# One product for both parts of h in the up projection of an encoder layer, with the two sums joined on VectorE

## The chip, the cores and the metric

The kernel runs on the 8 cores of one Trainium2 chip. Each core computes 256 of the 2048 token rows and exchanges nothing with the others. The metric is the device time in microseconds of the slowest core. TensorE (PE) multiplies; a product's stationary operand is loaded by a weight load (PEld), which overlaps the products before it. VectorE (DVE) and ScalarE (ACT) do the elementwise work, GpSimd (POOL) a few reciprocal roots, and SyncE (SP) issues the DMAs.

## What is computed

The reference is one encoder layer in float32, 1024 wide: two kinds of attention, an output projection, and a feed-forward block of width 4096. The change lies in the first half of the last step.

```python
h = rmsnorm(x, g_pre_mix);  p = h @ w_in          # [q_A|k_A|v_A|q_B|k_B|v_B]
A = global attention;  B = attention in a band of 128
x = x + rmsnorm(concat(A, B) @ w_o, g_post_mix)
h = rmsnorm(x, g_pre_ffn)
u = relu(h @ w_ffn_up)                            # 256 rows a core, 1024 -> 4096
f = (u * u) @ w_ffn_down                          # 4096 -> 1024
x = x + rmsnorm(f, g_post_ffn)
```

## The kernel before

TensorE takes its operands in a rounded form of float32 (fp32r in the rows). To keep float32's precision, each operand is split into a high part (the rounded value, made by ScalarE) and a low part (what is left, a subtraction on VectorE), and each product is made of three: high by high, high by low, low by high. `three_passes` (lines 107 to 110) issues these three, so that lines 108, 109 and 110 stand for the three products of every projection, and one has to go by operands and shapes to tell the stages apart. Both parts of h lie in `h_t[:, e, kk, row]`: e is 0 for high and 1 for low, kk is one of 8 blocks of 128 of the 1024 inputs, and row is one of the core's 256 rows. For a given kk the two parts are two runs of 256 numbers, 2048 numbers apart.

The feed-forward block walks a list of 64 steps (`STREAM`): up(0), up(1), up(2), down(0), up(3), down(1) and so on, each with one 512 KB piece of weights. A weight piece is loaded by SyncE into one of four raw buffers, ScalarE writes its high part into one of 8 ring slots (`high`, line 215), and VectorE its low part (`low`, line 228), five steps ahead of its use. An up step makes a tile of 128 of the 4096 hidden numbers for 256 rows: for each kk three products with the weights stationary and h moving, into one half of a bank of PSUM (`up`, line 1512). PSUM has 8 banks of 512 numbers; four of them hold hidden tiles in turn, four hold the outputs z. A down step takes 12 products of 512 columns, with the activation stationary (`down`).

Between the two, ScalarE takes the tile from PSUM with Relu (line 1464) and squares it into the rounded high part (line 1467); VectorE squares the same values in float32 (line 1484) and subtracts the high part for the low part (line 1487). The instructions of each engine run in the order in which the kernel lists them. On VectorE, in a step with an up tile, the low part of the weights five steps ahead stands first and the two activation instructions after it; on ScalarE the high part of the weights stands first, and the two activation instructions after it.

The first three up tiles are done by rows (`up_rows`, line 1520), since h comes one row tile of 128 rows after the other. TensorE's order there is: the output projection of the second row tile; `up_rows` of tiles 0 and 1 for the first rows; the transposes of the second rows' h (line 1390, four and four); `up_rows` of tile 2 for the first rows; `up_rows` of tiles 0, 1 and 2 for the second rows; then down(0), up(3), down(1) and on. These half tiles have 24 products of 128 columns each. The transposes wait for VectorE, which makes that h from the output projection (lines 1326, 1332 and 1335); behind them ScalarE and VectorE split h into its parts (lines 1308 and 1355).

The last three down steps are taken together, one output bank after the other: three down tiles per bank, so that the last activation tile is needed six products after the last up tile. Squares, a root and a scaling of each output bank follow, and the result is stored.

Of the kernel before, what the change touches and what calls it, by code (L numbers as in the profile page):

```python
# [16 lines left out]
ACT = mybir.ActivationFunctionType  # L17
ALU = mybir.AluOpType
# [10 lines left out]
KT = D // P  # L29
OWN = SEQ // CORES  # L30
# [67 lines left out]
def at_least(eng, sem, value):  # L98
    if value > 0:
        eng.wait_ge(sem, value)  # L100
# [6 lines left out]
def three_passes(nc, out, stat_hi, stat_lo, mov_hi, mov_lo, first, last):  # L107
    nc.tensor.matmul(out, stat_hi, mov_hi, start=first, stop=False)  # L108
    nc.tensor.matmul(out, stat_hi, mov_lo, start=False, stop=False)  # L109
    return nc.tensor.matmul(out, stat_lo, mov_hi, start=False, stop=last)  # L110
# [1310 lines left out]
def feed_forward(nc, a, out, k):  # L1421

    ring, ps, h_t, act_t, act_f, act_s, x1, rows, g_rows = (k[name] for name in ("ring", "ps", "h_t", "act_t", "act_f", "act_s", "x1", "xn", "g_rows"))
    ss, var, rstd, half = k["m_ss"], k["m_var"], k["m_rstd"], k["half"]
    high, low = k["pieces"][1:3]
    s = k["sem"]
    up_done, act_made, act_hi_made, act_lo_made, down_done = s("f_up_done"), s("f_act_made"), s("f_act_hi_made"), s("f_act_lo_made"), s("f_down_done")
    tile_done, squared, var_made, rstd_made, out_made, out_stored = (s(f"f_{x}") for x in ("tile_done", "squared", "var_made", "rstd_made", "out_made", "out_stored"))
    lo_made = k["lo_made"]
    AHEAD = 5  # L1430
    ROWS_AT = (12, 16)
    AS = 4
    UB = 4
    LAST = DOWN_LAG + 1
    BY_ROWS = 3
    HALVES = D // NB
    STEPS = len(STREAM)

    def product(m):
        return ps[:, 4 + (m + 2) % UB, 0:OWN]  # L1440

    def half_of(c):
        return slice(c * NB, (c + 1) * NB)

    def z(t, c):
        return ps[:, HALVES * t + c]

    def on_sync(sp):
        for t in range(OT):
            for c in range(HALVES):  # L1450
                sp.wait_ge(out_made, HALVES * t + c + 1)
                sp.dma_start(out[t][:, half_of(c)], rows[:, t, half_of(c)]).then_inc(out_stored, 16)
        sp.wait_ge(out_stored, 16 * OT * HALVES)

    def on_gpsimd(pool):
        for t in range(OT):
            pool.wait_ge(var_made, t + 1)
            nc.gpsimd.tensor_tensor(rstd[:, 2, t:t + 1], var[:, 2, t:t + 1], half[:, 0:1], ALU.pow).then_inc(rstd_made, 1)  # L1458

    def on_scalar(act, square_rows):  # L1460
        def activate(m):
            act.wait_ge(up_done, m + 1)
            at_least(act, act_lo_made, m - 2)
            nc.scalar.activation(act_f[:, m % 3], product(m), ACT.Relu).then_inc(act_made, 1)  # L1464
            act.drain()
            at_least(act, down_done, m - AS + 1)
            nc.scalar.activation(act_t[:, m % AS, 0], act_f[:, m % 3], ACT.Square).then_inc(act_hi_made, 1)

        for j, (kind, m) in enumerate(STREAM):
            if j + AHEAD < STEPS:  # L1470
                high(act, F_FIRST + j + AHEAD)
            if kind == "up":
                activate(m)
            if j in ROWS_AT:
                square_rows(act, ROWS_AT.index(j))
        for t in range(OT):
            for c in range(HALVES):
                act.wait_ge(tile_done, HALVES * t + c + 1)
                nc.scalar.activation(rows[:, t, half_of(c)], z(t, c), ACT.Square, accum_out=ss[:, 2, t, c:c + 1]).then_inc(squared, 1)

    def on_vector(dve, scaled_eps):
        def act_low(m):
            dve.wait_ge(act_made, m + 1)
            nc.vector.tensor_tensor(act_s[:, m % 3], act_f[:, m % 3], act_f[:, m % 3], ALU.mult)  # L1484
            dve.wait_ge(act_hi_made, m + 1)
            nc.vector.drain()
            nc.vector.tensor_tensor(act_t[:, m % AS, 1], act_s[:, m % 3], act_t[:, m % AS, 0].bitcast(F32), ALU.subtract).then_inc(act_lo_made, 1)  # L1487

        for j, (kind, m) in enumerate(STREAM):
            if j + AHEAD < STEPS:  # L1490
                low(dve, F_FIRST + j + AHEAD)
            if kind == "up":
                act_low(m)
            if j - 2 in ROWS_AT:
                scaled_eps(dve, ROWS_AT.index(j - 2))
        for t in range(OT):
            for c in range(HALVES):
                dve.wait_ge(squared, HALVES * t + c + 1)
                if c == 0:
                    nc.vector.tensor_scalar(var[:, 2, t:t + 1], ss[:, 2, t, 0:1], 1.0 / D, var[:, 1, t:t + 1], ALU.mult, ALU.add)  # L1500
                else:
                    dve.drain()
                    nc.vector.scalar_tensor_tensor(out=var[:, 2, t:t + 1], in0=ss[:, 2, t, 1:2], scalar=1.0 / D, in1=var[:, 2, t:t + 1],  # L1503
                                                   op0=ALU.mult, op1=ALU.add).then_inc(var_made, 1)
                nc.vector.tensor_tensor(rows[:, t, half_of(c)], z(t, c), g_rows[:, 2, half_of(c)], ALU.mult)
            dve.drain()
            dve.wait_ge(rstd_made, t + 1)
            for c in range(HALVES):
                nc.vector.scalar_tensor_tensor(out=rows[:, t, half_of(c)], in0=rows[:, t, half_of(c)], scalar=rstd[:, 2, t:t + 1],
                                               in1=x1[:, t, half_of(c)], op0=ALU.mult, op1=ALU.add).then_inc(out_made, 1)  # L1510

    def up(pe, j, m):
        slot = slot_of(F_FIRST + j)
        pe.wait_ge(lo_made, F_FIRST + j + 1)
        at_least(pe, act_made, m - UB + 1)
        for kk in range(KT):
            w = slice(kk * P, (kk + 1) * P)
            last = three_passes(nc, product(m), ring[:, slot, 0, w], ring[:, slot, 1, w], h_t[:, 0, kk], h_t[:, 1, kk], kk == 0, kk == KT - 1)
        last.then_inc(up_done, 1)

    def up_rows(pe, m, t):

        slot, rows_ = slot_of(F_FIRST + m), slice(t * P, (t + 1) * P)
        pe.wait_ge(lo_made, F_FIRST + m + 1)
        for kk in range(KT):
            if m == 0 and kk % (KT // 2) == 0:
                pe.wait_ge(k["h_lo_made"], HALVES * t + kk // (KT // 2) + 1)
            w = slice(kk * P, (kk + 1) * P)
            last = three_passes(nc, product(m)[:, rows_], ring[:, slot, 0, w], ring[:, slot, 1, w], h_t[:, 0, kk, rows_], h_t[:, 1, kk, rows_],
                                kk == 0, kk == KT - 1)  # L1530
        if t == OT - 1:
            last.then_inc(up_done, 1)

    def down(pe, m, t, c):
        j = STREAM.index(("down", m))
        slot = slot_of(F_FIRST + j)
        pe.wait_ge(lo_made, F_FIRST + j + 1)
        pe.wait_ge(act_lo_made, m + 1)
        rows_, w = slice(t * P, (t + 1) * P), half_of(c)
        last = three_passes(nc, z(t, c), act_t[:, m % AS, 0, rows_], act_t[:, m % AS, 1, rows_], ring[:, slot, 0, w], ring[:, slot, 1, w],  # L1540
                            m == 0, m == FF_TILES - 1)
        if m == FF_TILES - 1:
            last.then_inc(tile_done, 1)
        elif m < FF_TILES - LAST and t == OT - 1 and c == HALVES - 1:
            last.then_inc(down_done, 1)

    def on_tensor(pe):
        for m in range(BY_ROWS):
            up_rows(pe, m, OT - 1)
        for j, (kind, m) in enumerate(STREAM):  # L1550
            if kind == "up":
                if m >= BY_ROWS:
                    up(pe, j, m)
            elif m < FF_TILES - LAST:
                for t in range(OT):
                    for c in range(HALVES):
                        down(pe, m, t, c)
        for t in range(OT):
            for c in range(HALVES):
                for m in range(FF_TILES - LAST, FF_TILES):  # L1560
                    down(pe, m, t, c)

    k["up_done"], k["down_done"] = up_done, down_done
    return dict(sync=on_sync, gpsimd=on_gpsimd, scalar=on_scalar, vector=on_vector, tensor=on_tensor, up_rows=up_rows, ahead=AHEAD)


# [279 lines left out]
```

## Time and profile before

| what | value |
|---|---|
| median of three runs shown | 463.11 us (463.03 to 508.67) |
| the profiled execution's own time | 462.81 us |
| span of its slowest core (core 4) | 460.9 us |
| spans of its 8 cores | 456.2 to 460.9 us |
| busy: PE, DVE, ACT, POOL | 428.0, 310.9, 263.6, 110.4 us |
| mean granted clock of TensorE on core 4 | 0.979 |

The span is the time from the first to the last instruction of the slowest core; the execution's own time is 1.9 us longer. Busy time of TensorE includes the tails of products, which overlap the next product, so that the distance from one start to the next is what a product takes. Clock is the share of TensorE's full clock that was granted.

### The profile page before, as it was taken

Reading aid. Unit: us, or ns where it says so; the run is one execution under the profiler, and the core shown is the slowest. Engines: PE = TensorE matmul, PEld = TensorE weight load, DVE = VectorE, ACT = ScalarE, POOL = GpSimd, SP = SyncE. Lnnn points to the kernel's source line nnn. Section 1 sums busy time; section 2 is a strip of 40 time slices with the busy share of each in tenths; the row PEclk is TensorE's granted clock in tenths of the full one; section 3 lists DMA queues with packets and bytes.
Section 4 is the critical chain, followed back from the end, with each engine's and each line's share of the span. In section 5 each row is a group of like instructions: output and inputs, shape, how many; then the busy total and the mean of one; then the engine's idle time right before and its main releaser. Section 6 shows DMA issues by size and latency. Waiting matters only on the chain.

```text
span 460.9 us, 6678 instructions; the slowest of 8 cores (456.2 to 460.9 us)
## 1 busy us (share of the span) xinstructions
PE 428.0 (93%) x2458; PEld 367.8 (80%) x2458; DVE 310.9 (67%) x463; ACT 263.6 (57%) x409; POOL 110.4 (24%) x86
## 2 busy tenths in 40 slices
PE   2989799997796999999999999999999999999995
PEld 1767589987685777777878899999999999999983
DVE  3489788888987598986546776556655555555525
ACT  4484568755556688787773445445544444444412
POOL 4015212322146386967750000000000000000000
PEclk9998999999889799999999999999999999999999
DMA  7988877983200005000009347655556565555202
GB/s 208 317 251 238 256 216 237 301 192 139 93 1 2 0 0 184 0 0 2 1 2 290 126 148 219 212 186 176 178 205 197 178 205 177 199 184 186 91 0 92
DMA packets 21614, 67.84 MB, mean 147 GB/s; under 512 B 4644, under 2 KB 6309, under 8 KB 20558
## 3 DMA queue, kind: packets, MB, share of 16 engines
q1 hardware_dynamic: 21488, 67.35, 46.4%
q8 instruction: 20, 0.33, 0.3%
q10 hardware_dynamic: 94, 0.07, 0.1%
q14 instruction: 12, 0.10, 0.1%
HBM read 66.33 MB, written 1.06 MB: 146 GB/s over the span
## 4 chain that ended last, share of the span: by engine, by line
PE 68%; DVE 11%; DMA 7%; ACT 6%; issue 3%; POOL 2%; DVEq 1%; SPq 1%; POOLq 0%; ACTq 0%
PE ps L108 16%; PE ps L109 15%; PE ps L110 15%; DMA sb_raw<-in_x_chunks 4%; PE ps L1137 3%; PE ps L1138 3%; PE ps L1198 3%; PE ps L1188 3%; DMA sb_raw<-in_w_in 2%; PE ps L1120 2%; DVE sb_kt L231 1%; PE ps L902 1%; POOL sb_head_rstd L396 1%; DMA sb_q_b<-sb_g_row_max 1%; ACT sb_ring L215 1%
## 5 line engine op out<-in xcount | busy, mean ns | idle before, releaser
L228 DVE TENSOR_TENSOR sb_ring<-sb_raw,sb_ring 128x1024 fp32r<-128x1024 f32 x82 | 96.9, 1221 | 18.0 <-ACT sb_ring L215 17.4
L215 ACT ACTIVATE sb_ring<-sb_raw 128x1024 fp32r<-128x1024 f32 x86 | 86.5, 1051 | 3.9 <-DMA sb_raw<-in_x_chunks 2.9
L108 PE MATMUL ps<-sb_kt,sb_ring 128*128 128x256 f32 (+2 forms) x296 | 85.6, 289 | 0.0
L109 PE MATMUL ps<-sb_kt,sb_ring 128*128 128x256 f32 (+2 forms) x296 | 85.4, 288 | 0.0
L110 PE MATMUL ps<-sb_kt,sb_ring 128*128 128x256 f32 (+2 forms) x296 | 85.1, 288 | 0.0
L1464 ACT ACTIVATE sb_act_f<-ps 128x256 f32<-128x256 f32 x32 | 12.3, 384 | 86.1 <-PE ps L110 86.1
L108 PEld LDWEIGHTS ps<-sb_kt,sb_ring 128*128 128x128 f32 x296 | 56.6, 191 | 2.0
L109 PEld LDWEIGHTS ps<-sb_kt,sb_ring 128*128 128x128 f32 x296 | 56.7, 192 | 2.0
L110 PEld LDWEIGHTS ps<-sb_kt,sb_ring 128*128 128x128 f32 x296 | 56.7, 192 | 0.8
L108 PE MATMUL ps<-sb_ring,sb_act_t 128*128 128x512 f32 x128 | 50.9, 397 | 0.2 <-DVE sb_act_t L1487 0.2
L109 PE MATMUL ps<-sb_ring,sb_act_t 128*128 128x512 f32 x128 | 50.5, 395 | 0.0
L1046 POOL TENSOR_TENSOR sb_arena<-sb_arena,sb_ring 128x1024 f32<-128x1024 f32 x20 | 48.0, 2402 | 9.8 <-ACT sb_ring L1057 7.4
L110 PE MATMUL ps<-sb_ring,sb_act_t 128*128 128x512 f32 x128 | 50.3, 393 | 0.0
L1484 DVE TENSOR_TENSOR sb_act_s<-sb_act_f 128x256 f32<-128x256 f32 x32 | 13.6, 425 | 53.4 <-ACT sb_act_f L1464 53.4
L1147 DVE TENSOR_TENSOR sb_ring<-ps,sb_ring 128x1024 fp32r<-128x1024 f32 x32 | 39.1, 1223 | 13.3 <-ACT ps L1058 12.7
L108 PE MATMUL ps<-sb_ring 128*128 128x256 f32 (+1 forms) x128 | 43.4, 339 | 3.7 <-DVE sb_ring L228 2.1
L1458 POOL TENSOR_TENSOR sb_m_rstd<-sb_m_var,sb_half 128x1 f32<-128x1 f32 x2 | 1.1, 550 | 188.6 <-DVE sb_m_var L1503 188.6
L1057 ACT ACTIVATE sb_ring<-ps 128x1024 fp32r<-128x1024 f32 x32 | 32.9, 1028 | 21.0 <-PE ps L1138 21.0
L109 PE MATMUL ps<-sb_ring 128*128 128x256 f32 (+1 forms) x128 | 42.3, 331 | 0.0
L110 PE MATMUL ps<-sb_ring 128*128 128x256 f32 (+1 forms) x128 | 42.2, 330 | 0.0
L1104 DVE TENSOR_REDUCE sb_part_max<-ps 128x1 f32<-128x1024 f32 x24 | 29.2, 1216 | 5.3 <-PE ps L1120 5.2
L1058 ACT ACTIVATE ps<-ps 128x1024 f32<-128x1024 f32 x32 | 32.6, 1020 | 0.0
(172 smaller groups left out, 854.2 us busy)
## 6 DMA issues: line engine op xcount, KB each, us to landing
sb_raw<-in_w_up SPq DMA_DIRECT2D x32, 512.0 KB, 3.9
sb_raw<-in_w_down SPq DMA_DIRECT2D x32, 512.0 KB, 4.3
sb_raw<-in_x_chunks SPq DMA_DIRECT2D x16, 512.0 KB, 6.4
sb_arena<-in_x_rows SPq DMA_DIRECT2D x8, 1024.0 KB, 8.1
sb_raw<-in_w_in SPq DMA_DIRECT2D x12, 512.0 KB, 6.3
sb_raw<-in_w_o SPq DMA_DIRECT2D x8, 512.0 KB, 7.3
sb_arena<-bias_row SPq DMA_DIRECT2D x1, 1536.0 KB, 10.3
sb_x_own<-in_x_own SPq DMA_DIRECT2D x1, 1024.0 KB, 7.3
```

The costliest lines, as they stand in the source:

```text
L108: nc.tensor.matmul(out, stat_hi, mov_hi, start=first, stop=False)
L109: nc.tensor.matmul(out, stat_hi, mov_lo, start=False, stop=False)
L110: return nc.tensor.matmul(out, stat_lo, mov_hi, start=False, stop=last)
L215: nc.scalar.activation(part(i, 0), as_part(raw[:, i % RAW], i), ACT.Copy).then_inc(hi_made, 1)
L228: nc.vector.tensor_tensor(part(i, 1), as_part(raw[:, i % RAW], i), part(i, 0).bitcast(F32), ALU.subtract).then_inc(lo_made, 1)
L1046: nc.gpsimd.tensor_tensor(p_sum[:, b], first, p_hi[:, (UNITS_A * n + u) % PS].bitcast(F32), ALU.add).then_inc(added, 1)
L1057: nc.scalar.activation(p_hi[:, at % PS], scored(u), ACT.Exp).then_inc(p_hi_ready, 1)
L1058: nc.scalar.activation(scored(u), scored(u), ACT.Exp).then_inc(probs_ready, 1)
L1104: nc.vector.tensor_reduce(part_max[:, n % 2, m // PER, m % PER:m % PER + 1], max_bank(n, m).rearrange("p b c -> p (b c)"), AX, ALU.max).th ...
L1137: nc.tensor.matmul(bank, kt[:, g, 0, keys], q_a[:, n], start=True, stop=False)
L1138: last = nc.tensor.matmul(bank, kt[0:HD + 1, g, 1, keys], q_max[0:HD + 1, n], start=False, stop=True)
L1147: nc.vector.tensor_tensor(low_slot(at), scored(u), p_hi[:, at % PS].bitcast(F32), ALU.subtract).then_inc(p_lo_ready, 1)
```

## The change

The tile of an up step now has 512 numbers in PSUM, a whole bank: one half (e = 0) for the sum of high by high and low by high, the other (e = 1) for high weights by low h. For each kk one product has the weights' high part stationary and both parts of h moving (512 columns for a whole tile, 2 by 128 for a half), and a second one has the weights' low part stationary and h's high part moving (256 or 128 columns). The middle one of the three products is gone.

The two halves are added on VectorE: a copy of half 1 from PSUM, an addition of half 0, and one instruction for Relu and square. ScalarE then only copies the square into its high part. These three VectorE instructions stand in front of the low part of the weights in the order of a step; the subtraction for the activation's low part stays behind it. TensorE may overwrite a bank when the addition is done.

```diff
     def product(m):
-        return ps[:, 4 + (m + 2) % UB, 0:OWN]
+        return ps[:, 4 + (m + 2) % UB].rearrange("p (e c) -> p e c", e=2)
...
         def activate(m):
-            act.wait_ge(up_done, m + 1)
-            at_least(act, act_lo_made, m - 2)
-            nc.scalar.activation(act_f[:, m % 3], product(m), ACT.Relu).then_inc(act_made, 1)
-            act.drain()
+            act.wait_ge(act_made, m + 1)
             at_least(act, down_done, m - AS + 1)
-            nc.scalar.activation(act_t[:, m % AS, 0], act_f[:, m % 3], ACT.Square).then_inc(act_hi_made, 1)
+            nc.scalar.activation(act_t[:, m % AS, 0], act_s[:, m % 3], ACT.Copy).then_inc(act_hi_made, 1)
...
+        def square(m):
+            dve.wait_ge(up_done, m + 1)
+            nc.vector.tensor_copy(act_f[:, m % 3], product(m)[:, 1])
+            dve.drain()
+            nc.vector.tensor_tensor(act_f[:, m % 3], product(m)[:, 0], act_f[:, m % 3], ALU.add).then_inc(summed, 1)
+            dve.drain()
+            at_least(dve, act_hi_made, m - 2)
+            nc.vector.scalar_tensor_tensor(out=act_s[:, m % 3], in0=act_f[:, m % 3], scalar=0.0, in1=act_f[:, m % 3],
+                                           op0=ALU.max, op1=ALU.mult).then_inc(act_made, 1)
         def act_low(m):
-            dve.wait_ge(act_made, m + 1)
-            nc.vector.tensor_tensor(act_s[:, m % 3], act_f[:, m % 3], act_f[:, m % 3], ALU.mult)
             dve.wait_ge(act_hi_made, m + 1)
-            nc.vector.drain()
             nc.vector.tensor_tensor(act_t[:, m % AS, 1], act_s[:, m % 3], act_t[:, m % AS, 0].bitcast(F32), ALU.subtract).then_inc(act_lo_made, 1)
         for j, (kind, m) in enumerate(STREAM):
+            if kind == "up":
+                square(m)
             if j + AHEAD < STEPS:
                 low(dve, F_FIRST + j + AHEAD)
             if kind == "up":
...
     def up(pe, j, m):
-        at_least(pe, act_made, m - UB + 1)
+        at_least(pe, summed, m - UB + 1)
         for kk in range(KT):
             w = slice(kk * P, (kk + 1) * P)
-            last = three_passes(nc, product(m), ring[:, slot, 0, w], ring[:, slot, 1, w], h_t[:, 0, kk], h_t[:, 1, kk], kk == 0, kk == KT - 1)
+            nc.tensor.matmul(product(m), ring[:, slot, 0, w], h_t[:, :, kk], start=kk == 0, stop=False)
+            last = nc.tensor.matmul(product(m)[:, 0], ring[:, slot, 1, w], h_t[:, 0, kk], start=False, stop=kk == KT - 1)
...
     def up_rows(pe, m, t):
-            last = three_passes(nc, product(m)[:, rows_], ring[:, slot, 0, w], ring[:, slot, 1, w], h_t[:, 0, kk, rows_], h_t[:, 1, kk, rows_],
-                                kk == 0, kk == KT - 1)
+            nc.tensor.matmul(product(m)[:, :, rows_], ring[:, slot, 0, w], h_t[:, :, kk, rows_], start=kk == 0, stop=False)
+            last = nc.tensor.matmul(product(m)[:, 0, rows_], ring[:, slot, 1, w], h_t[:, 0, kk, rows_], start=False, stop=kk == KT - 1)
```

## Rows read from the trace of the kernel before

**Rows 1.** The page's busy time of TensorE: busy us, share of the span, instructions.

```profile
PE 428.0 (93%) x2458; PEld 367.8 (80%) x2458; DVE 310.9 (67%) x463; ACT 263.6 (57%) x409; POOL 110.4 (24%) x86
```

**Rows 2.** The chain of waits from 255 us on, shares by line.

```profile
by line: PE ps L108 31.3%; PE ps L109 31.3%; PE ps L110 31.1%; issue 2.0%; PE ps L1390 0.9%; DVE sb_xn L1509 0.4%; ACT sb_xn L1479 0.3%; DVEq L1568 0.3%; POOLq L1568 0.3%; POOL sb_m_rstd L1458 0.3%; DVE sb_act_t L1487 0.2%; ACT sb_act_t L14
```

**Rows 3.** A window: bounds, length, busy of five engines, clock, DMA share, GB/s.

```profile
425.00:445.00 20.00, 20.00 (x129) 18.07 (x128) 10.04 (x13) 8.01 (x12) 0.00 (x0) 1.00 0.22 73
```

**Rows 4.** TensorE in order of time, half tiles: start, us, instruction.

```profile
265.61 0.28 PE L109 MATMUL ps<-sb_kt,sb_ring 128*128 128x128 f32 x1
270.75 0.28 PE L110 MATMUL ps<-sb_kt,sb_ring 128*128 128x128 f32 x1
270.86 1.06 PE L1390 MATMUL ps<-sb_ident,sb_xn 128*128 128x128 f32 x8
...
271.68 0.31 PE L108 MATMUL ps<-sb_kt,sb_ring 128*128 128x128 f32 x1
...
282.43 0.45 PE L108 MATMUL ps<-sb_ring,sb_act_t 128*128 128x512 f32 x1
```

**Rows 5.** TensorE in order: one down step, a whole up tile, the next down.

```profile
440.77 0.40 PE L108 MATMUL ps<-sb_ring,sb_act_t 128*128 128x512 f32 x1
...
443.56 0.28 PE L108 MATMUL ps<-sb_kt,sb_ring 128*128 128x256 f32 x1
...
446.42 0.40 PE L108 MATMUL ps<-sb_ring,sb_act_t 128*128 128x512 f32 x1
```

**Rows 6.** TensorE in order of time, output projection: two products, 28 starts apart.

```profile
252.63 0.39 PE L109 MATMUL ps<-sb_ring,sb_kt 128*128 128x512 f32 x1
...
258.98 0.39 PE L110 MATMUL ps<-sb_ring,sb_kt 128*128 128x512 f32 x1
```

**Rows 7.** TensorE in order of time: 16 products of 65 columns, and what follows.

```profile
240.09 0.41 PE L1212 MATMUL ps<-sb_fold,sb_arena 128*128 128x65 f32 x2
...
241.88 0.48 PE L108 MATMUL ps<-sb_ring,sb_kt 128*128 128x512 f32 x1
```

**Rows 8.** VectorE in order of time, around the second row tile's h.

```profile
268.88 0.74 DVE L1332 SCALAR_TENSOR_TENSOR sb_x<-sb_x,sb_m_rstd,sb_x_own 128x512 f32<-128x512 f32 x1
269.70 0.75 DVE L1335 SCALAR_TENSOR_TENSOR sb_xn<-sb_x,sb_rstd,sb_g_rows 128x512 f32<-128x512 f32 x1
272.15 1.29 DVE L1355 TENSOR_TENSOR sb_kt<-ps,sb_kt 128x512 fp32r<-128x512 f32 x2 [1.70 <-ACT sb_kt L1308]
273.58 3.50 DVE L228 TENSOR_TENSOR sb_ring<-sb_raw,sb_ring 128x1024 fp32r<-128x1024 f32 x3
```

**Rows 9.** ScalarE in order of time, same stretch.

```profile
271.52 1.09 ACT L1308 ACTIVATE sb_kt<-ps 128x512 fp32r<-128x512 f32 x2 [5.08 <-PE ps L1390]
272.49 2.95 ACT L215 ACTIVATE sb_ring<-sb_raw 128x1024 fp32r<-128x1024 f32 x3
```

**Rows 10.** Groups of VectorE by form: busy us, mean ns, idle before.

```profile
L839 DVE TENSOR_TENSOR sb_arena<-ps,sb_rden 128x256 f32<-128x256 f32 x4 | 1.7, 419 | 4.1 <-PE ps L887 4.1
```

**Rows 11.** The last activation tile in order of time: ScalarE, VectorE, TensorE.

```profile
446.62 0.38 ACT L1464 ACTIVATE sb_act_f<-ps 128x256 f32<-128x256 f32 x1 [4.77 <-PE ps L110]
447.08 0.42 ACT L1467 ACTIVATE sb_act_t<-sb_act_f 128x256 fp32r<-128x256 f32 x1
447.60 0.42 DVE L1487 TENSOR_TENSOR sb_act_t<-sb_act_s,sb_act_t 128x256 fp32r<-128x256 f32 x1
448.17 0.47 PE L108 MATMUL ps<-sb_ring,sb_act_t 128*128 128x512 f32 x1 [0.19 <-DVE sb_act_t L1487]
```

**Rows 12.** TensorE's start after two waits [us idle before], and windows behind each.

```profile
35.47 1.69 PE L651 MATMUL ps<-sb_ident,sb_arena 128*128 128x128 f32 x8 [2.48 <-DVE sb_arena L552]
50.47 1.09 PE L651 MATMUL ps<-sb_ident,sb_arena 128*128 128x128 f32 x8 [1.39 <-DVE sb_arena L552]
36.00:39.00 3.00, 3.00 (x11) 2.57 (x10) 3.00 (x5) 2.40 (x4) 0.37 (x1) 0.50 0.59 183
51.00:54.00 3.00, 3.00 (x18) 2.48 (x15) 2.77 (x4) 3.00 (x6) 1.84 (x1) 1.00 0.72 265
```

More of the change, by code:

```diff
@@ L1428, in feed_forward @@
     tile_done, squared, var_made, rstd_made, out_made, out_stored = (s(f"f_{x}") for x in ("tile_done", "squared", "var_made", "rstd_made", "out_made", "out_stored"))
-    lo_made = k["lo_made"]
+    lo_made, summed = k["lo_made"], s("f_summed")
     AHEAD = 5
```

## The prediction

> **What bounds the kernel now.** I read the chain of waits first. From 255 us on it is the three product lines, 31% each, and little else [rows 2]: in the feed-forward block nothing ends a wait but TensorE itself. The page has TensorE busy 93% of the span, in 2458 products [rows 1], but busy time counts the overlapping tails, so I don't use it as a price. The window view has TensorE busy in all of 425 to 445 us, at clock 1.00, while VectorE is busy half of it and ScalarE 40% [rows 3]. So the price of the change is the distance between product starts, read from TensorE's list in order of time.
>
> 128 columns: from the second to the 48th half-tile product 5.14 us for 46 starts, 0.1117 us each [rows 4]. 256 columns: a whole up tile of 24 takes 446.42 - 443.56 = 2.86 us, 0.1192 each [rows 5]. 512 columns: a down step of 12 takes 443.56 - 440.77 = 2.79 us, 0.2325 each [rows 5]. So 256 costs half of 512, but 128 costs nearly as much as 256. Something other than columns sets the price of the short ones: 16 products of 65 columns take 1.79 us, 0.1119 each [rows 7]. Each product here has a weight load of its own, and I take 0.112 us to be that load's pace.
>
> **The change, part by part.**
>
> *Whole tiles.* 29 tiles (3 to 31) of 8 groups: 232 groups. Before, 3 x 0.1192 = 0.3576. After, 0.2325 + 0.1192 = 0.3517, which is 0.0059 less; 232 x 0.0059 = **1.37 us less**. That is nearly nothing, since the same columns go through and only a weight load goes, which was covered. The 512-column product may also take 0.2268, as in the output projection (6.35 us for 28 starts [rows 6]): 2.7 us less. I take 0.2325, from the same stretch and the same DMA load. No row has a product with moving operands in two runs. The lower end is that of two products in contiguous operands, 0.2384: no gain.
>
> *Half tiles.* Three tiles of two halves of 8 groups: 48 groups. Before, 3 x 0.1117 = 0.3351. After, 256 columns in two runs of 128 (0.1192) and 128 columns (0.1117): 0.2309, which is 0.1042 less, 48 x 0.1042 = 5.00 us. Ends: 0.2234 for two bare weight loads (5.4 less), and 0.3351 if the two runs cost two products (nothing). I take 0.2309, since two weight loads instead of three is what the change surely does.
>
> The Trainium skill's TensorE: Matmul & The Clock Gate, section Back-to-back issue gap, gives an isolated gap of N / 2.4 + 2.5 ns, 56 ns at 128 columns. By it the halves would save 0.1 us in all instead of 5.0, and the rows on 128 and 65 columns speak against it here, at 0.112.
>
> *What of the 5.00 reaches the end.* The first two half tiles (16 groups, 1.67 us less) stand before the transposes of the second rows' h, which TensorE reached at 270.86 [rows 4], just behind VectorE's last xn: 269.70 + 0.75 = 270.45 [rows 8]. VectorE's chain there hangs on the output projection and does not move. After: TensorE comes at 269.19, does the first four transposes (0.41, half of 271.68 - 270.86) and waits from 269.60 to 270.60 (270.45 and a hop of 0.15, as from 447.60 + 0.42 to 448.17 [rows 11]). The other four end at about 271.05, where before the next product started at 271.68: 0.63 kept, 1.04 lost. The 32 groups behind it save 3.33 in full, so that down(0) could start at 282.43 - 0.63 - 3.33 = 278.47 [rows 4]: **3.96 us less**.
>
> *Is its operand there by then?* h's parts: ScalarE 271.25 to 271.80, VectorE to 272.45 (halves of 1.09 and 1.29 [rows 8, 9]). Then VectorE makes the low parts of two pieces, behind ScalarE's first high part at 272.8 (0.98 each), 1.17 each, to 275.2. The first tile's sums are done at about 274.9, so its new work starts at 275.2: copy 0.42, addition 0.42, Relu and square 0.45, two gaps of 0.08. A PSUM operation of 256 columns is 0.419 [rows 10]; the gap is 268.88 + 0.74 to 269.70 [rows 8]; the last lies between 0.42 (two tensors, 256 columns [rows 11]) and 0.75 (the same form at 512 [rows 8]), near the former, and I take 0.45. That ends at 276.65; the low part of a piece (ScalarE's copy beside it) at 277.82; the subtraction 0.42 later, at 278.24, and 278.39 with the hop. The margin is 0.08 us, so I cost it at nothing; if it fails, down(0) is late by as much, 1 us if every gap is 0.3.
>
> *The steady steps.* ScalarE loses 0.38 a tile and VectorE gains 0.42 + 0.45 and two gaps, 1.03 us in a period of 5.6; it is then at some 70%. The low part of piece j + 5 is now queued behind VectorE's wait for up(m): it is made about 2.7 us after that tile ends, and needed four steps, 11 us, after it. SyncE's load of piece j + 9 waits for it and has four further steps. TensorE's wait on a bank is three tiles old. POOL has no part in it. Nothing of this reaches the path.
>
> *The last tile.* Its chain is the path: Relu at 446.62, square at 447.08, subtraction at 447.60, TensorE at 448.17, having waited 0.19 [rows 11]. Relu's 0.46 gives way to 0.42 + 0.08 + 0.42 + 0.08 + 0.45 and a hop of 0.05 to ScalarE, 1.50: **1.04 us more**, between 0.9 and 1.4. No cover is left, as the six products ahead are used up already.
>
> *Sum.* -3.96 - 1.37 + 1.04 = -4.3. The profiled execution took 462.81 us (span 460.9 and 1.9 around it), so 458.5; the median of the runs shown is 0.30 higher: **458.8 us**.
>
> **The rivals.**
>
> *Two runs cost two products* (slower). If a product restarts for its second run, or is issued as two, the halves take 0.3351 and the whole tiles' groups 0.3576 as before; TensorE gains nothing, and the tail's 1.04 is left: **464.1**. It decides from a surcharge of 4.3 / 280 = 0.015 us on each of 280 products. For it: no row has such an operand. Against it: the columns are contiguous in runs of 128 or more. The Trainium skill's PSUM — Partial Sum Buffer, section Specifications (TRN2), says that any non-contiguous access pattern slows matmuls significantly; the half tiles write two runs with a hole, and no run here shows it. Chance 0.13.
>
> *The wide product is cheaper.* 512 columns at 0.2268 [rows 6]: 232 x 0.0057 = 1.3 less, **457.5**. For it: one bank and many products into it, as there. Against it: the next stretch has 0.2325 throughout. Chance 0.14.
>
> *The clock falls in the new wait.* Behind an idle of 2.48 us the clock was 0.50 for the next 3 us, behind one of 1.39 it stayed at 1.00 [rows 12]. The new wait is 1.0 with four transposes in front of it. If it falls, 3 us at half speed lose 1.5, **460.3**, and twice that **461.8**. Chance 0.10.
>
> *Columns alone set the pace.* If 128 columns cost half of 256, the halves save nothing (3 x 0.0596 against 0.1192 + 0.0596), nor do the whole tiles, and the tail is left: 464.1. The rows exclude it unless these products change their price. Chance 0.02.
>
> **How the numbers follow.** The forecast, 458.8 with 457.8 to 459.9 from its bounds, has 0.61. The range 456.7 to 462.0 takes in the cheaper product and the clock, 0.85 with the forecast, less a little for what a run scatters; it leaves out the cases without gain. Two per cent, about what a measurement of this kernel can tell from no change, is 9.3 us. The halves' 5.4, the whole tiles' 2.7 and no loss anywhere come to 8.1, so faster by over 2% has 0.02. Slower by over 2% needs a surcharge far beyond two products, or a VectorE that doesn't keep up, 0.02. Within 2%: 0.96.
>
> **What would show it.** TensorE's list has 280 products fewer, 2178. A whole tile takes about 2.81 us instead of 2.86, a half tile 1.85 instead of 2.68; 2.68 would mean two products' price. The transposes of the second rows show a wait of about 1 us for VectorE; down(0) starts near 278.4 in the span. The last activation tile shows TensorE waiting about 1.2 us for the activation's subtraction. The granted clock is 1.00 from 270 us on. The forecast is wrong if down(0) waits for VectorE by more than a few tenths, or if the feed-forward period is not near 5.6 us.

## The result, and the profile after

The changed kernel takes 458.32 us (median of six runs) against 463.07 for the kernel before beside it. The ratio is 0.9899, with a 95% interval of 0.9874 to 0.9925: faster by 1.0%, clear of the scatter, though less than 2%. The forecast was 458.8, in a range of 456.7 to 462.0. The page of the profile after (span; busy time, share and instructions):

```profile
span 456.7 us, 6149 instructions; the slowest of 8 cores (449.9 to 456.7 us)
PE 421.1 (92%) x2178; PEld 349.6 (77%) x2178; DVE 333.6 (73%) x527; ACT 251.0 (55%) x377; POOL 111.0 (24%) x86
```

TensorE has the 2178 products that were forecast, 280 fewer than in [rows 1]. VectorE is busier by 23 us and ScalarE less busy by 13.

The cores reach the feed-forward block at different times (one core began it at 260.5 us before, another at 265.55), so a microsecond is read better from a stretch than from a span. I use one stretch throughout: **from TensorE's first half-tile product to its last product of the program.** In some of the runs below some cores had a lower clock ahead of it or in it, so the experiments are compared by it, on a core and in a stretch at full clock. Here are its two ends on core 4 of the kernel before, 455.01 - 265.55 = 189.46 us (start, length, instruction):

```profile
265.55 0.22 PE L108 MATMUL ps<-sb_kt,sb_ring 128*128 128x128 f32 x1
...
455.01 0.39 PE L110 MATMUL ps<-sb_ring,sb_act_t 128*128 128x512 f32 x1
```

And TensorE's list on core 2 of the kernel after, from the first half-tile product through the transposes to down(0):

```profile
265.75 0.28 PE L1537 MATMUL ps<-sb_kt,sb_ring 128*128 128x256 f32 x1
...
269.40 0.61 PE L1390 MATMUL ps<-sb_ident,sb_xn 128*128 128x128 f32 x4
270.70 0.66 PE L1390 MATMUL ps<-sb_ident,sb_xn 128*128 128x128 f32 x4 [0.69 <-DVE sb_xn L1335]
271.11 0.36 PE L1537 MATMUL ps<-sb_kt,sb_ring 128*128 128x256 f32 x1
...
271.38 0.33 PE L1537 MATMUL ps<-sb_kt,sb_ring 128*128 128x256 f32 x1
...
278.31 0.33 PE L1537 MATMUL ps<-sb_kt,sb_ring 128*128 128x256 f32 x1
...
278.54 0.45 PE L108 MATMUL ps<-sb_ring,sb_act_t 128*128 128x512 f32 x1
```

One sees three things. The transposes (L1390) are now two groups, with 0.69 us idle before the second, released by VectorE's xn. From 271.38 to 278.31 there are 30 pairs of products at 0.2310 us. And down(0) starts 12.79 us after the first product, where it started 16.88 after it before [rows 4]: 4.09 us gained. Note how the pair is recorded: 0.17 from the wide product to the narrow one, and 0.06 from that to the next. Only the sum of a pair means something.

The last up tile, the next down step, the product that waits for the last activation tile, and the last product of all:

```profile
438.38 0.39 PE L1525 MATMUL ps<-sb_kt,sb_ring 128*128 128x512 f32 x1
...
441.19 0.39 PE L108 MATMUL ps<-sb_ring,sb_act_t 128*128 128x512 f32 x1
...
443.88 0.47 PE L108 MATMUL ps<-sb_ring,sb_act_t 128*128 128x512 f32 x1 [1.15 <-DVE sb_act_t L1492]
...
450.72 0.40 PE L110 MATMUL ps<-sb_ring,sb_act_t 128*128 128x512 f32 x1
```

The up tile takes 2.81 us (2.86 in [rows 5]). From the down step's start to the waiting product it is 2.69, against 446.42 to 448.17, 1.75, before [rows 5, 11]: 0.94 lost. The stretch is 450.72 - 265.75 = 184.97, 4.49 us shorter. The window over it has the full clock (bounds, length, busy of PE, PEld, DVE, ACT and POOL, clock, DMA share, GB/s):

```profile
265.00:451.00 186.00, 184.16 (x957) 155.28 (x955) 133.29 (x214) 77.67 (x111) 1.11 (x2) 1.00 0.51 171
```

### The profile page after: what moved, and what is told of

Read it like the earlier page. It is cut to its first block, busy times and chain, and to the rows that moved or that the text cites. A ratio compares the mean times of both kernels' runs of the same rounds, so it can differ in the third digit from the quotient of the medians.

```text
span 456.7 us, 6149 instructions; the slowest of 8 cores (449.9 to 456.7 us)
## 1 busy us (share of the span) xinstructions
PE 421.1 (92%) x2178; PEld 349.6 (77%) x2178; DVE 333.6 (73%) x527; ACT 251.0 (55%) x377; POOL 111.0 (24%) x86
## 4 chain that ended last, share of the span: by engine, by line
PE 67%; DVE 11%; DMA 8%; ACT 6%; issue 3%; DVEq 2%; POOL 1%; SPq 1%; POOLq 0%; ACTq 0%
PE ps L1525 12%; PE ps L108 9%; PE ps L109 9%; PE ps L110 9%; PE ps L1526 6%; DMA sb_raw<-in_w_in 4%; PE ps L1137 3%; PE ps L1138 3%; PE ps L1198 3%; PE ps L1188 3%; DMA sb_raw<-in_x_chunks 2%; PE ps L1120 2%; PE ps L1537 1%; DVE sb_arena L552 1%; DMA sb_q_b<-sb_g_row_max 1%
## 5 line engine op out<-in xcount | busy, mean ns | idle before, releaser
L228 DVE TENSOR_TENSOR sb_ring<-sb_raw,sb_ring 128x1024 fp32r<-128x1024 f32 x82 | 99.3, 1221 | 4.0 <-ACT sb_ring L215 3.7
L1525 PE MATMUL ps<-sb_kt,sb_ring 128*128 128x512 f32 x232 | 82.9, 398 | 0.0
L1464 ACT ACTIVATE sb_act_t<-sb_act_s 128x256 fp32r<-128x256 f32 x32 | 13.4, 418 | 97.6 <-DVE sb_act_s L1487 97.6
L1526 PE MATMUL ps<-sb_kt,sb_ring 128*128 128x256 f32 x232 | 65.0, 280 | 0.0
L1525 PEld LDWEIGHTS ps<-sb_kt,sb_ring 128*128 128x128 f32 x232 | 43.6, 188 | 10.8
L1526 PEld LDWEIGHTS ps<-sb_kt,sb_ring 128*128 128x128 f32 x232 | 43.8, 189 | 1.3
L1482 DVE COPY sb_act_f<-ps 128x256 f32<-128x256 f32 x32 | 13.6, 424 | 38.3 <-PE ps L1526 38.3
L108 PEld LDWEIGHTS ps<-sb_ring 128*128 128x128 f32 x128 | 25.0, 195 | 9.1 <-DVE sb_ring L228 4.0
L1137 PE MATMUL ps<-sb_q_a,sb_kt 128*128 128x512 f32 x64 | 28.4, 444 | 2.8 <-DMA sb_q_b<-sb_g_row_max 2.3
```

The costliest lines, as they stand in the source:

```text
L228: nc.vector.tensor_tensor(part(i, 1), as_part(raw[:, i % RAW], i), part(i, 0).bitcast(F32), ALU.subtract).then_inc(lo_made, 1)
L1137: nc.tensor.matmul(bank, kt[:, g, 0, keys], q_a[:, n], start=True, stop=False)
L1525: nc.tensor.matmul(product(m), ring[:, slot, 0, w], h_t[:, :, kk], start=kk == 0, stop=False)
L1526: last = nc.tensor.matmul(product(m)[:, 0], ring[:, slot, 1, w], h_t[:, 0, kk], start=False, stop=kk == KT - 1)
```

## The experiments

The theory after the result: the gain lies in the products. A half-tile group loses one of three weight loads, and these set its pace; a whole-tile group loses next to nothing. What is lost again is lost at two places, ahead of the transposes and at the last tile, both times to a chain through VectorE. The rivals: the gain comes from the other activation path; two-run operands have a price; VectorE is close to being the bound.

**1. Three products everywhere, on the new path.** In this diff and in that of 4, `w_hi` and `w_lo` stand for `ring[:, slot, 0, w]` and `ring[:, slot, 1, w]`, and the lines are shortened.

```diff
-    nc.tensor.matmul(product(m), w_hi, h_t[:, :, kk], start=kk == 0, stop=False)
+    nc.tensor.matmul(product(m)[:, 0], w_hi, h_t[:, 0, kk], start=kk == 0, stop=False)
+    nc.tensor.matmul(product(m)[:, 1], w_hi, h_t[:, 1, kk], start=False, stop=False)
     last = nc.tensor.matmul(product(m)[:, 0], w_lo, h_t[:, 0, kk], ...)
```

> The changed kernel with its new path through VectorE, but with three products per group again everywhere: high by low goes by itself into the second half of the bank. Measured is the stretch from the first half-tile product to the last product of the program, 189.46 us before and 184.97 after the change. Theory (the gain lies in the products alone: the halves lose a weight load per group, the whole tiles a little, and the new path costs only at the last tile): a half tile takes 2.68 us and a whole one 2.86 again, no wait of 0.7 us ahead of the transposes, TensorE waits about 1.15 us for the last tile's low part, and the stretch is 189.46 + 0.94 = 190.4. Rival (part of the gain comes from the lighter ScalarE path or from sums kept in two halves of a bank): the stretch stays below 189.4.

Core 0, first and last product of the stretch:

```profile
262.26 0.22 PE L1538 MATMUL ps<-sb_kt,sb_ring 128*128 128x128 f32 x1
...
452.66 0.40 PE L110 MATMUL ps<-sb_ring,sb_act_t 128*128 128x512 f32 x1
```

190.40 us. (`up_rows` is edited in the same way.) The new path alone costs 0.94, all of it at the last tile (TensorE waits 1.14 us there). The rival of a gain from the path falls.

**2. and 3. One part of the change at a time.** The same edit as in 1 in the whole tiles only (2), and in the half tiles only (3).

> One product for both parts of h in the half tiles alone; whole tiles have three products (into two halves of a bank). Theory (the parts of the sum add up): half tiles 1.85 us, whole tiles 2.86, the stretch 190.4 - 4.09 = 186.3. Rival (the halves' gain is only moved: what TensorE saves there comes back as a later wait once the whole tiles are not shorter): the stretch is above 187.5.

The same two products with the half tiles fused, core 0:

```profile
274.41 0.28 PE L1538 MATMUL ps<-sb_kt,sb_ring 128*128 128x256 f32 x1
...
460.77 0.40 PE L110 MATMUL ps<-sb_ring,sb_act_t 128*128 128x512 f32 x1
```

> One product for both parts of h in the whole tiles alone; half tiles have three products. Theory: whole tiles 2.81 us, half tiles 2.68, the stretch 190.4 - 29 x 0.046 = 189.06, which is hardly below the kernel before: for whole tiles alone the change would not pay for its last tile by more than 0.4 us. Rival (a product in two runs has a price that the halves hide): whole tiles take 2.86 or more, the stretch 190.4 or more.

And with the whole tiles fused, core 0:

```profile
261.27 0.22 PE L1537 MATMUL ps<-sb_kt,sb_ring 128*128 128x128 f32 x1
...
450.32 0.40 PE L110 MATMUL ps<-sb_ring,sb_act_t 128*128 128x512 f32 x1
```

186.36 and 189.05 us. Against 190.40 the half tiles are worth 4.04 and the whole tiles 1.35; together 5.39, and the kernel with both is 190.40 - 184.97 = 5.43 below. The parts add up, and nothing of the half tiles' gain comes back as a wait when the whole tiles are not shorter. On its own, the part that touches 29 of 32 tiles would have gained 0.41 us over the kernel before.

**4. One run instead of two.**

```diff
-    product(m) as "p (e c)",  h_t as "p (e k c)"
+    product(m) as "p (t e c)", h_t as "p (k t e c)"      # t: block of 128 rows
-    nc.tensor.matmul(product(m)[:, :, rows_], w_hi, h_t[:, :, kk, rows_], ...)
+    nc.tensor.matmul(product(m)[:, t], w_hi, h_t[:, kk, t], ...)
```

> The changed kernel with h and the bank laid out by block of 128 rows, then part: the wide product reads and writes one contiguous run (256 numbers in a half tile, 512 in a whole one), and the narrow product of a whole tile reads and writes two runs of 128. Theory (runs have no price): half tiles 1.85, whole tiles 2.81, stretch 184.97 within 0.1. Rival (non-contiguous patterns slow a product): at 0.015 us for a second run the 48 half groups lose 0.7 us, visible as half tiles of 1.73, and in whole tiles the wide product gets cheaper by what the narrow one gets dearer.

First and last product of the stretch, core 0:

```profile
273.19 0.28 PE L1538 MATMUL ps<-sb_kt,sb_ring 128*128 128x256 f32 x1
...
458.15 0.40 PE L110 MATMUL ps<-sb_ring,sb_act_t 128*128 128x512 f32 x1
```

184.96 us, and down(0) again 12.78 after the first product. Within a whole tile's group the narrow product starts 0.235 us after the wide one and the next wide one 0.116 after that, in both kernels, so no price has moved from one to the other. Neither an operand in two runs of 128 or 256 numbers nor a sum in two runs of 128 costs anything here. The Trainium skill's PSUM — Partial Sum Buffer, section Specifications (TRN2), says that any non-contiguous pattern slows matmuls significantly; with runs this long this case does not show it.

**5. A narrower narrow product.** In the half tiles the product with the weights' low part takes 64 of 128 columns and leaves the others out.

```diff
+    part = slice(t * P, t * P + P // 2)
-    last = nc.tensor.matmul(product(m)[:, 0, rows_], w_lo, h_t[:, 0, kk, rows_], ...)
+    last = nc.tensor.matmul(product(m)[:, 0, part], w_lo, h_t[:, 0, kk, part], ...)
```

> The narrow product of the half tiles takes 64 of its 128 columns and leaves the others out. Theory (a short product costs its weight load): a pair still takes 0.231 us, a half tile 1.85, and the stretch stays at 184.97. Rival (columns set the price): 64 columns less are 0.028 us less a pair, a half tile takes 1.62, and of 1.34 us in 48 pairs the 0.9 behind the transposes reach the end: 184.1.

Two wide products on core 0, eleven pairs apart:

```profile
267.39 0.36 PE L1537 MATMUL ps<-sb_kt,sb_ring 128*128 128x256 f32 x1
...
269.89 0.36 PE L1537 MATMUL ps<-sb_kt,sb_ring 128*128 128x256 f32 x1
```

(269.89 - 267.39) / 11 = 0.2273 a pair, where 0.2310 stood: half the columns save 0.004 us, and not 0.028. The stretch is 184.84. So a short product has a price that hardly depends on its columns, 0.1137 in this pair. Every product has a weight load of its own, so this run does not tell whether the load or the product itself has that price. A place in the kernel before does (core 4), where the first of several products of 65 columns had its load made while a long product ran:

```profile
220.03 0.19 PEld L1212 LDWEIGHTS ps<-sb_fold,sb_arena 128*128 128x128 f32 x1 [0.24 <-issue]
220.45 0.22 PE L1212 MATMUL ps<-sb_fold,sb_arena 128*128 128x65 f32 x1
220.46 0.19 PEld L1212 LDWEIGHTS ps<-sb_fold,sb_arena 128*128 128x128 f32 x1 [0.24 <-issue]
220.51 0.28 PE L1212 MATMUL ps<-sb_fold,sb_arena 128*128 128x65 f32 x1
220.57 0.19 PEld L1213 LDWEIGHTS ps<-sb_ident,sb_arena 128*128 128x128 f32 x1
220.62 0.28 PE L1213 MATMUL ps<-sb_ident,sb_arena 128*128 128x65 f32 x1
```

The second product follows the first at 0.06 us. The third follows the second at 0.11, as its load follows the load before it, and the second and third start 0.05 us after their own loads' starts. So a short product can follow another at half the price, and the price of 0.11 goes with its weight load and not with the product itself. The pair's pace is that of its two loads. The Trainium skill's TensorE: Matmul & The Clock Gate, section LDWEIGHTS (loading the stationary operand), gives columns / 1.2 ns, 107 ns for 128; the runs agree within 7%, at 112 to 114.

**6. The last tile the old way.** Tile 31 alone has three products into one sum, Relu and square on ScalarE.

```diff
 def activate(m):
+    if m == FF_TILES - 1:
+        ...                                   # wait for up_done, Relu and Square as before the change
+        return
 def square(m):
+    if m == FF_TILES - 1:
+        dve.wait_ge(act_made, m + 1)
+        nc.vector.tensor_tensor(act_s[:, m % 3], act_f[:, m % 3], act_f[:, m % 3], ALU.mult)
+        ...
+        return
```

> The last activation tile (31) alone goes the old way: three products into one sum, Relu and square on ScalarE, square and subtraction on VectorE. Theory (the three VectorE steps in a row are what the last tile pays): TensorE's wait for the last low part falls from 1.15 us to 0.2, the tile's products take 0.05 more, the stretch is 184.97 - 0.94 + 0.05 = 184.1, and the time 0.9 us below the changed kernel. Rival (the wait is for something else, a weight piece or the order of the subtraction): the wait stays near 1.1.

Core 0: the down step behind the last up tile, the product that waits for the last tile, and the last product:

```profile
437.27 0.40 PE L108 MATMUL ps<-sb_ring,sb_act_t 128*128 128x512 f32 x1
...
438.95 0.47 PE L108 MATMUL ps<-sb_ring,sb_act_t 128*128 128x512 f32 x1
...
445.79 0.40 PE L110 MATMUL ps<-sb_ring,sb_act_t 128*128 128x512 f32 x1
```

438.95 - 437.27 = 1.68 instead of 2.69, and the stretch, from the first product at 261.78, is 184.01, 0.96 less, though this tile, with three products a group, takes 0.05 more. Run 1 had three products a group and the new chain, and kept the loss; here the chain is the old one, and the loss is gone. So it is the length of the chain.

**7. Work in the wait ahead of the transposes.**

```diff
-    turn_xn(pe, 1)
-    up_rows(pe, 2, 0)
+    turn_xn(pe, 1, [0])
+    up_rows(pe, 2, 0, range(0, KT // 2))
+    turn_xn(pe, 1, [1])
+    up_rows(pe, 2, 0, range(KT // 2, KT))
...
+    if j == 0:
+        act_low(m)
+        low(dve, F_FIRST + AHEAD - 1)
     if j + AHEAD < STEPS:
         low(dve, F_FIRST + j + AHEAD)
-    if kind == "up":
+    if kind == "up" and j > 0:
         act_low(m)
```

On VectorE the first activation tile so comes ahead of the low parts of weight pieces 4 and 5.

> TensorE does half of tile 2's products for the first rows between the two sets of four transposes, so that it works while VectorE makes the last of the second rows' h; VectorE makes the first activation tile ahead of the low parts of weight pieces 4 and 5. Theory (the time saved ahead of the transposes was lost to VectorE's fixed chain, and the first activation tile is VectorE's next limit): the wait of 0.69 us goes, less two restarts of 0.1, and the stretch is 184.97 - 0.75 = 184.2. Rival (h's parts for the second rows, or the first activation tile, become late by as much): the stretch stays within 0.2 of 184.97 and a wait of 0.5 to 0.9 us appears at the second rows' first product or at down(0).

Core 0, the two groups of transposes, and down(0):

```profile
266.28 0.62 PE L1390 MATMUL ps<-sb_ident,sb_xn 128*128 128x128 f32 x4
...
267.60 0.64 PE L1390 MATMUL ps<-sb_ident,sb_xn 128*128 128x128 f32 x4
...
274.51 0.44 PE L108 MATMUL ps<-sb_ring,sb_act_t 128*128 128x512 f32 x1
```

No idle time stands before the second group any more, and down(0) comes 274.51 - 262.63 = 11.88 us after the first product (12.79 before the edit). The stretch is 184.07, 0.90 less, where 0.75 was expected: from the last transpose's end, 269.40 + 0.41, to the next group at 270.70 the wait was worth 0.89 and not the 0.69 of idle time, and the two restarts cost next to nothing.

**8. Both edits**, run twice; the second time beside the changed kernel itself.

> The last two kernels' edits together. Theory (both losses are on the path and far apart): stretch 184.97 - 0.89 - 0.75 = 183.3, time about 1.6 us below the changed kernel. Rival (the first edit's gain is given back before the last tile): stretch near 184.1.

> The changed kernel once more, beside the next kernel on the same chip. All theories: stretch 184.97, time 1% below the kernel before.

> Both edits together once more, for its time. Theory: stretch 183.08, time about 1.9 us below the changed kernel on the same chip. Rival (the start or end around the stretch moves against it): less than 0.8 us below.

The last edit's stretch, core 3:

```profile
263.33 0.28 PE L1557 MATMUL ps<-sb_kt,sb_ring 128*128 128x256 f32 x1
...
446.43 0.40 PE L110 MATMUL ps<-sb_ring,sb_act_t 128*128 128x512 f32 x1
```

183.10 us, and 183.08 to 183.10 on the cores compared in the two runs; the changed kernel beside it has 184.96 again. 0.96 and 0.90 add up to the 1.86 gained. In time, on one chip, the changed kernel has 0.9908 of the kernel before (0.9875 to 0.9940), the one with both edits 0.9853 (0.9796 to 0.9911). The second is better by the stretch, and the intervals overlap.

**9. and 10. How much room VectorE has.** One or two multiplications of 1024 columns more per tile, behind `act_low`, whose results nobody reads.

```diff
     act_low(m)
+    nc.vector.tensor_tensor(x_own[:, 1], x_own[:, 0], x_own[:, 0], ALU.mult)
+    nc.vector.tensor_tensor(g_rows[:, 0], x_own[:, 0], x_own[:, 0], ALU.mult)      # in the second only
```

> The changed kernel with one more VectorE multiplication of 1024 columns per activation tile, 1.2 us, whose result nobody reads. VectorE idles 1.50 us in a period of 5.61. Theory (VectorE's added work is hidden with 1.5 us to spare per tile): period 5.607 as before, stretch 184.97. Rival (VectorE is nearly the bound): the period grows by more than 0.3 us, the stretch by more than 8.

VectorE on core 0, the copies of two tiles one period apart, with the idle time before them:

```profile
391.80 0.42 DVE L1482 COPY sb_act_f<-ps 128x256 f32<-128x256 f32 x1 [0.42 <-PE ps L1528]
...
397.40 0.42 DVE L1482 COPY sb_act_f<-ps 128x256 f32<-128x256 f32 x1 [0.42 <-PE ps L1528]
```

The period is 5.60, the stretch 184.96, and VectorE still idles 0.42 us ahead of the copy in each period. So the work that the change gave it was hidden with room to spare.

> Two such multiplications per tile, 2.35 us. Theory: VectorE is the bound by 2.35 - 1.5 = 0.85 us a period, so that the stretch is some 20 to 25 us longer and TensorE waits for low parts. Rival (the queue ahead holds more than one period of work, or the idle time is not usable): stretch unchanged, or longer by more than 40.

The same two rows with two multiplications:

```profile
418.21 0.42 DVE L1482 COPY sb_act_f<-ps 128x256 f32<-128x256 f32 x1
...
424.44 0.42 DVE L1482 COPY sb_act_f<-ps 128x256 f32<-128x256 f32 x1
```

The period is 6.23, VectorE no longer idles ahead of the copy, and the stretch is 472.56 - 259.01 = 213.55: 28.6 longer, more than the 20 to 25 expected. From down(0) to the down step behind the last up tile it takes 452.47 - 271.81 = 180.66, against 441.19 - 278.54 = 162.65 in the changed kernel: 18.0 of the 28.6. TensorE waits there 25 times for the low part of a weight piece (VectorE, line 228), 9.1 us of idle time in all. I had left out the end: the last two activation tiles find VectorE behind, and TensorE waits for them. The two down steps, and the two products with the idle time before each in brackets:

```profile
271.81 0.45 PE L108 MATMUL ps<-sb_ring,sb_act_t 128*128 128x512 f32 x1
...
452.47 0.46 PE L108 MATMUL ps<-sb_ring,sb_act_t 128*128 128x512 f32 x1
...
458.69 0.77 PE L108 MATMUL ps<-sb_ring,sb_act_t 128*128 128x512 f32 x1 [5.29 <-DVE sb_act_t L1492]
...
463.22 0.76 PE L108 MATMUL ps<-sb_ring,sb_act_t 128*128 128x512 f32 x1 [2.91 <-DVE sb_act_t L1492]
```

These 8.2 us take the place of the last tile's 1.15, which is 7 more. At the end of the first of these waits the granted clock falls from full to half, 1.2 GHz, as two windows show (columns as above, the clock third from the end):

```profile
453.00:458.60 5.60, 0.40 (x2) 0.00 (x0) 5.43 (x9) 0.60 (x2) 0.00 (x0) 0.99 0.00 0
458.60:462.00 3.40, 1.62 (x3) 0.83 (x3) 3.23 (x5) 0.00 (x0) 0.00 (x0) 0.50 0.00 0
```

Products of 512 columns then take 0.43 us instead of 0.23, some 15 of them, 3 us. The three parts make 28 of the 28.6 us; the cause of the rest stays open. That VectorE has about 1.5 us a tile to spare holds; what exceeds it is paid once more at the end.

## Why the prediction was right, point by point

*The chain and the price of a product.* The price was read from the distances between TensorE's starts, and that held. The distances before gave the groups after: 0.2309 a half group forecast, 0.2310 found; 0.0059 less a whole group forecast, 0.047 in 8 groups, and the step from one down to the next is 0.047 us shorter as an average of 26 (5.653 to 5.607). That the weight load sets the price of a short product was only assumed; it is what run 5 and the rows beside it show.

*The half tiles.* 3.96 us was forecast up to down(0), 4.09 found. The step that missed was the wait ahead of the transposes: I took a hop of 0.15 us from VectorE to TensorE, from a product that waits for a subtraction. xn ends at 269.90 + 0.75 = 270.65 and the transposes start at 270.70, a hop of 0.05. That is 0.10 of the miss; the other 0.04 lies in my sum, where 270.60 + 0.41 is 271.01 and not 271.05. TensorE reached the first group at 269.40, as worked out (269.19 and the core's offset of 0.20). So of the 1.67 us saved ahead of the transposes 0.77 was kept (first product to the one after them: 6.13 before, 271.11 - 265.75 = 5.36 after) and not 0.63; the 3.33 behind them came as 3.32. VectorE's list on core 2 shows the chain:

```profile
269.90 0.75 DVE L1335 SCALAR_TENSOR_TENSOR sb_xn<-sb_x,sb_rstd,sb_g_rows 128x512 f32<-128x512 f32 x1
...
272.97 2.36 DVE L228 TENSOR_TENSOR sb_ring<-sb_raw,sb_ring 128x1024 fp32r<-128x1024 f32 x2 [0.25 <-ACT sb_ring L215]
275.25 0.42 DVE L1482 COPY sb_act_f<-ps 128x256 f32<-128x256 f32 x1
...
276.61 1.22 DVE L228 TENSOR_TENSOR sb_ring<-sb_raw,sb_ring 128x1024 fp32r<-128x1024 f32 x1
277.74 0.42 DVE L1492 TENSOR_TENSOR sb_act_t<-sb_act_s,sb_act_t 128x256 fp32r<-128x256 f32 x1
```

*Down(0)'s operand.* The margin was forecast at 0.08 us; the subtraction ends at 277.74 + 0.42 = 278.16, and down(0) starts at 278.54, on TensorE's own pace. With the core's offset I had it at 278.44: the chain is 0.3 shorter, and the term of nothing held with some 0.3 to spare instead of 0.08.

*The whole tiles.* 1.37 forecast, 1.35 by run 3 against run 1.

*The steady steps.* Nothing of VectorE's work reached the path (run 9), and it is busy 70% of the time as forecast. But its gain was put too high: in ten periods it is busy 39.39 us (340 to 396.07 on core 2), against 32.10 before (340 to 396.53 on core 4), which is 0.73 a tile and not 1.03.

*The last tile.* 1.04 more was forecast, 0.94 found, with 1.15 us of idle time where about 1.2 was forecast. The three VectorE steps, ScalarE's copy and the subtraction:

```profile
441.39 0.42 DVE L1482 COPY sb_act_f<-ps 128x256 f32<-128x256 f32 x1 [2.69 <-PE ps L1526]
441.89 0.42 DVE L1484 TENSOR_TENSOR sb_act_f<-ps,sb_act_f 128x256 f32<-128x256 f32 x1
442.40 0.42 DVE L1487 SCALAR_TENSOR_TENSOR sb_act_s<-sb_act_f 128x256 f32<-128x256 f32 x1
442.86 0.42 ACT L1464 ACTIVATE sb_act_t<-sb_act_s 128x256 fp32r<-128x256 f32 x1 [5.19 <-DVE sb_act_s L1487]
443.31 0.43 DVE L1492 TENSOR_TENSOR sb_act_t<-sb_act_s,sb_act_t 128x256 fp32r<-128x256 f32 x1 [0.48 <-ACT sb_act_t L1464]
```

From 441.39 to 442.40 it is two steps of 0.50, as forecast; the Relu and square takes 0.42 where I had 0.45, so that ScalarE starts 1.47 after the first step and not 1.50. The other 0.07 I had left as before: the subtraction starts 0.45 after ScalarE's instruction, and it was 447.60 - 447.08 = 0.52 [rows 11].

*The rivals.* Two runs at the price of two products: refuted by run 4. Columns alone: by run 5. The clock stayed at full through the stretch, with idle times of 0.69 and 1.15. The cheaper wide product is not there: a group takes 0.351.

*The sum.* -4.3 forecast, -4.49 in the stretch: the misses at the half tiles and at the last tile are small and go the same way. The medians differ by 4.75; the other 0.26 is less than the executions scatter (457.47 to 459.10 us after), and no run here says more of it.

## What to carry to other kernels

Price a product by the distance between starts for each width, and look where the distance stops falling: below that width the weight load was the price here, and sharing one load between two operands paid (4.04 us in 3 tiles). Above it the same columns go through and the sharing was worth little (1.35 us in 29 tiles). When work moves to a chain of steps on another engine, charge that chain once, at the place where nothing is left to cover it (the last tile), and try to leave that one place on the old path.

## What the hardware showed

Recorded starts within an alternating pair are uneven (0.17 and 0.06 us) while the pair is steady at 0.231: a single distance there misleads. A short product can follow another at 0.06 us when its load does not come right behind another load (220.45 and 220.51 in run 5's rows), and follows at 0.11 when it does. An idle of 5.29 us ended in half the clock; idle times of 0.69 and 1.15 did not, as the 1.39 of [rows 12] did not.
